# A two-layer hybrid decoder trunk: stage-ending projections tile by tile, with the norms between them

### Which function is being tuned?

```python
for i in range(2):
    u = rmsnorm(h, mix_norm_gain[i])
    fq, fk, fv, fg, hq, hf, hi, hg = split(u @ w_in[i])
    a_out = head_rmsnorm(forgetting_attention(fq, fk, fv, fg, ...), fox_out_gain[i])
    r_out = head_rmsnorm(hgrn2_recurrence(hq, hf, hi, ...), hgrn_out_gain[i]) * silu(hg)
    h = h + concatenate([a_out, r_out]) @ w_out[i]              # 1024 x 1024
    u = rmsnorm(h, ffn_norm_gain[i])
    if i == 0:
        h = h + (silu(u @ w_gate) * (u @ w_up)) @ w_down        # width 2816
    else:
        h = h + moe_swiglu(u, ...)                              # top 2 of 8 experts, width 3584
    u = rmsnorm(h, ple_norm_gain[i])
    h = h + (p[i] @ w_ple[i]) * sigmoid(u @ w_ple_gate[i])      # 1024 x 1024
return rmsnorm(h, final_norm_gain)
```

### What does the change do?

The output projections, the first FFN block and the gate projections run all chunks for tile 0 and then all for tile 1, and a chunk counts as consumed in the second pass. Norms run for one tile at a time, tile 0's transposes standing between tile 1's products. ScalarE takes the root straight from the sum, with its table loaded by an explicit instruction ahead; the last multiplication of the refinement goes into the scaling. x is loaded as two tiles and ahead of the gain rows, which ScalarE's queue now loads. The last FFN block works down by tiles. In the tail the last expert's result is added through four banks instead of one, between the two halves of the embedding, and the final norm goes by tiles. The diff, cut to its core, in the order SyncE, ScalarE, VectorE, TensorE:

```diff
         def _(sp):
-            sp.dma_start(h[:, :, :], x[0].rearrange("(t p) d -> p t d", p=P)).then_inc(x_in, 16)
...
+            for t in range(TT):
+                sp.dma_start(h[:, t, :], x[0, t * P:(t + 1) * P, :]).then_inc(x_in[t], 16)
...
-            def norm(k, ready, c):
-
-                if k > 0:
-                    hi_upto(c + 2)
-                for t in range(TT):
-                    ready(t)
-                    nc.scalar.activation(sqrow[t], h[:, t, :], ACT.Square, accum_out=ssq[:, t:t + 1]).then_inc(sq_done, 1)
-                root(ms, ry, ry_ready, (ms_ready, k + 1))
-                if k == 0:
-                    hi_upto(c + 1)
-                if k < 3 * DEPTH and k != MOE_NORM:
-                    hi_parts(TURN_NORM[k])
-                if k == 0:
-                    hi_upto(c + 2)
+            def norm(k, t):
+
+                nc.scalar.activation(un[:, t, :], h[:, t, :], ACT.Square, accum_out=ssq[:, t:t + 1]).then_inc(sq_done, 1)
+                act.wait_ge(sq_done, k * TT + t + 1)
+                nc.scalar.activation(ry[:, t:t + 1], ssq[:, t:t + 1], ACT.Sqrt, bias=eps[:, :], scale=1.0 / D).then_inc(ry_ready, 1)
...
-            norm(1, lambda t: act.wait_ge(h_ready[1], 2 * TT), STATIC.index(("out", 0, 1, 1)))
+            out0 = STATIC.index(("out", 0, 0, 0))
+            nc.scalar.preload_act_table(ACT.Sqrt)
+            hi_upto(out0 + 5)
+            act.wait_ge(h_ready[1], 2)
+            norm(1, 0)
+            hi_upto(out0 + 6)
+            hi_parts(TURN_NORM[1], 0)
+            hi_upto(out0 + 7)
+            act.wait_ge(h_ready[1], 4)
+            norm(1, 1)
+            nc.scalar.preload_act_table(ACT.Silu)
+            hi_upto(out0 + 8)
+            hi_parts(TURN_NORM[1], 1)
             load_wfg(1)
...
-            ple(1, lambda t: None, gate_in, NSTATIC)
-            norm(6, lambda t: act.wait_ge(h_ready[6], 2 * TT), NSTATIC)
+            nc.scalar.preload_act_table(ACT.Sqrt)
+            for t in range(TT):
+                act.wait_ge(hacc, n_items * 4 + (2 * t + 3))
+                norm(5, t)
+            hi_parts(TURN_NORM[5], 0)
+            hi(LEAD, n_items)
+            hi_parts(TURN_NORM[5], 1)
+            nc.scalar.preload_act_table(ACT.Sigmoid)
+            gate(1, 0, 0, first_gate[1], 1)
+            gate(1, 0, 1, first_gate[1], 2)
+            nc.scalar.preload_act_table(ACT.Sqrt)
+            act.wait_ge(h_ready[6], 2)
+            norm(6, 0)
+            nc.scalar.preload_act_table(ACT.Sigmoid)
+            for n in range(2):
+                gate(1, 1, n, consumed, n_items * EXP_LOADS + (NSTATIC + 3 + 2 * n))
+            nc.scalar.preload_act_table(ACT.Sqrt)
+            act.wait_ge(h_ready[6], 4)
+            norm(6, 1)
...
-
-                norm_stats(MOE_NORM)
+            def norm_root(k, t):
+
+                c = slice(t, t + 1)
+                dve.wait_ge(sq_done, k * TT + t + 1)
+                V.tensor_scalar(ms[:, c], ssq[:, c], 1.0 / D, EPS, ALU.mult, ALU.add).then_inc(dchain, 1)
+                chain[0] += 1
+                dve.wait_ge(ry_ready, k * TT + t + 1)
+                link(V.reciprocal(ry[:, c], ry[:, c]))
+                link(V.scalar_tensor_tensor(rt[:, c], ry[:, c], ry[:, c], ms[:, c], ALU.mult, ALU.mult))
+                link(V.tensor_scalar(rt[:, c], rt[:, c], -0.5, 1.5, ALU.mult, ALU.add))
+
...
             mixer(0)
-            norm(1)
+            out0 = STATIC.index(("out", 0, 0, 0))
+            lo_upto(out0 + 3)
+            dve.wait_ge(first_out[0], 1)
+            add_to_h(0, 0, bank(0), h_ready[1])
+            lo_upto(out0 + 4)
+            dve.wait_ge(first_out[0], 2)
+            add_to_h(0, 1, bank(2), h_ready[1])
+            norm(1, 0)
+            lo_upto(out0 + 5)
+            gains(TURN_NORM[1], 0, norm_rows(1))
+            dve.wait_ge(consumed, done(("out", 0, 0, 1)))
+            add_to_h(1, 0, bank(1), h_ready[1])
+            lo_upto(out0 + 6)
+            dve.wait_ge(consumed, done(("out", 0, 1, 1)))
+            add_to_h(1, 1, bank(3), h_ready[1])
+            norm(1, 1)
+            lo_upto(out0 + 7)
+            gains(TURN_NORM[1], 1, norm_rows(1))
...
-            for j in range(4):
-                add_expert(n_items, j)
-            dve.wait_ge(hacc, n_items * 4 + 5)
-            ple(1, lambda: [lo(k, n_items) for k in range(LEAD, len(TAIL))], lambda n: None)
-
-            norm_stats(6)
-            dve.wait_ge(fgain_in, 16)
-            for t in range(TT):
-                link(V.tensor_scalar(fout[:, t, :], h[:, t, :], ry[:, t:t + 1], None, ALU.mult))
-                V.tensor_tensor(fout[:, t, :], fout[:, t, :], fgain, ALU.mult).then_inc(out_ready, 1)
+            for n in range(2):
+                add_last(0, n)
+            norm(5, 0)
+            for n in range(2):
+                add_last(1, n)
+            gains(TURN_NORM[5], 0, norm_rows(5))
+            norm(5, 1)
+            lo(LEAD, n_items)
+            gains(TURN_NORM[5], 1, norm_rows(5))
+            for t in range(TT):
+                for n in range(2):
+                    add_ple(1, t, n)
+                norm_root(6, t)
+                link(V.tensor_tensor(ry[:, t:t + 1], ry[:, t:t + 1], rt[:, t:t + 1], ALU.mult))
+                dve.wait_ge(fgain_in, 16)
+                V.scalar_tensor_tensor(fout[:, t, :], h[:, t, :], ry[:, t:t + 1], fgain, ALU.mult, ALU.mult).then_inc(out_ready, 1)
...
+            def one_tile(o, w, t, hf, nk):
+
+                wh, wl = w
+                s = slice(t * P, (t + 1) * P)
+                for k in range(nk):
+                    kk = hf * HALF + k
+                    last = product(o, uTh[:, kk, s], uTl[:, kk, s], wh[:, k, :], wl[:, k, :], start=kk == 0, stop=kk == KT - 1)
+                return last
+
...
                 pe.wait_ge(mix_ready[l], 2 * TT)
                 for t in range(TT):
                     transposes(t)
+                pe.wait_ge(uT_ready, 4 * TURN_MIX[l] + 2)
+                for n, hf in QUARTERS:
+                    last = one_tile(bank(2 * n), arrived(("out", l, n, hf)), 0, hf, HALF)
+                    if hf == 1:
+                        last.then_inc(first_out[l], 1)
                 pe.wait_ge(uT_ready, 4 * TURN_MIX[l] + 4)
-                for n in range(2):
-                    for hf in range(2):
-                        both_tiles([bank(2 * n + t) for t in range(TT)], arrived(("out", l, n, hf)), hf, HALF)
...
+                for n, hf in QUARTERS:
+                    one_tile(bank(2 * n + 1), arrived(("out", l, n, hf)), 1, hf, HALF).then_inc(consumed, 1)
+                    if (n, hf) == (0, 1):
+                        norm(3 * l + 1, 0)
...
+            def gated(l, chunk_in, turn_next):
+
+                ready = split_before(TURN_NORM[3 * l + 2])
+                pe.wait_ge(uT_ready, ready + 2)
+                for n, hf in QUARTERS:
+                    last = one_tile(bank(4 + n), chunk_in(1 + 2 * n + hf), 0, hf, HALF)
+                    if hf == 1:
+                        last.then_inc(first_gate[l], 1)
+                    if (n, hf) == (0, 0):
+                        norm(3 * l + 2, 1)
+                pe.wait_ge(uT_ready, ready + 4)
+                for n, hf in QUARTERS:
+                    one_tile(bank(6 + n), chunk_in(1 + 2 * n + hf), 1, hf, HALF).then_inc(consumed, 1)
+                    if (n, hf) == (1, 0):
+                        turn_next()
 
...
+            for t in range(TT):
+                pe.wait_ge(uT_ready, split_before(TURN_NORM[1]) + 2 * t + 2)
+                for kind, b0 in (("fg", 0), ("fu", 2)):
+                    for hf in range(2):
+                        last = one_tile(bank(b0 + t), arrived((kind, 0, 0, hf)), t, hf, HALF)
+                        if t == 1:
+                            last.then_inc(consumed, 1)
+                    if t == 0 and kind == "fg":
+                        norm(1, 1)
+            for r in range(1, FFR - 1):
+                pe.wait_ge(ffsil, 2 * r)
                 gate_up("fg", r, 0)
...
+            L = FFR - 1
+            pe.wait_ge(ffsil, 2 * L)
+            for t in range(TT):
+                last = one_tile(bank(t)[:, 0:NC // 2], arrived(("fg", 0, L, 0)), t, 0, KT)
+                if t == 0:
+                    turn_hidden(L - 1)
+            last.then_inc(consumed, 1)
+            pe.wait_ge(ffT_ready, 2 * (L - 1) + 2)
+            both_tiles([bank(2 + t)[:, 0:NC // 2] for t in range(TT)], arrived(("fu", 0, L, 0)), 0, KT)
+            for t in range(TT):
+                for hf in range(2):
+                    w = arrived(("fd", 0, L - 1, hf))
+                    for c in range(2):
+                        last = down_part(w, t, 2 * hf + c, c, ffT, False, False)
+                    if t == 1:
+                        last.then_inc(consumed, 1)
+                    if t == 0 and hf == 0:
+                        turn_hidden(L)
+                if t == 1:
+                    norm(2, 0)
+                pe.wait_ge(ffT_ready, 2 * L + t + 1)
```

(149 more changed lines are left out.)

313 lines of the change are left out of this document (177 added, 136 removed).

### What did one profiled run look like?

The page is one execution under the profiler, slowest core; times in us unless marked ns, Lnnn a source line. Parts: engine busy times, 40 slices in busy tenths (PEclk is TensorE's granted clock), DMA queues, the critical chain, the costliest instruction groups (busy, mean ns, idle before and its releaser), DMA issues.

```text
span 1706.9 us, 21438 instructions
## 1 busy us (share of the span) xinstructions
PE 1582.4 (93%) x8127; PEld 1336.9 (78%) x8127; DVE 1289.7 (76%) x1084; ACT 1018.1 (60%) x853; POOL 14.5 (1%) x35
## 2 busy tenths in 40 slices
PE   5997799998799778999999999999999999999975
PEld 5986688886698667888888888888888888888864
DVE  5976444445597656898888988889889888988863
ACT  4546243434354625667767777677776767677642
POOL 3000000000000000000000000000000000000000
PEclk9998899999899888999999999999999999999987
DMA  8430355554344035999999999999999999999930
GB/s 249 149 125 24 109 195 193 178 180 138 101 149 137 24 105 201 369 378 328 373 370 327 377 339 359 374 342 357 374 345 356 374 339 358 377 335 365 374 133 25
DMA packets 203166, 439.70 MB, mean 258 GB/s; under 512 B 12072, under 2 KB 31088, under 8 KB 203120
## 3 DMA queue, kind: packets, MB, share of 16 engines
q1 hardware_dynamic: 197040, 437.32, 72.6%
q10 hardware_dynamic: 6080, 1.74, 0.5%
HBM read 437.98 MB, written 1.05 MB: 257 GB/s over the span
## 4 chain that ended last, share of the span: by engine, by line
PE 85%; DVE 10%; ACT 3%; issue 1%; ACTq 0%; POOL 0%; DVEq 0%; POOLq 0%
PE bank L1192 25%; PE bank L1194 25%; PE bank L1193 25%; PE bank L1469 2%; DVE wlo L753 2%; PE bank L1500 1%; PE bank L1187 1%; PE bank L1265 1%; DVE uTl L803 1%; ACT work L502 1%; PE bank L1482 1%; PE bank L1483 1%; ACT work L579 0%; DVE work L798 0%; PE bank L1328 0%
## 5 line engine op out<-in xcount | busy, mean ns | idle before, releaser
L753 DVE TENSOR_TENSOR wlo<-raw,whi 128x2048 fp32r<-128x2048 f32 x415 | 935.0, 2287 | 129.4 <-ACT whi L672 92.8
L672 ACT ACTIVATE whi<-raw 128x2048 fp32r<-128x2048 f32 x341 | 633.0, 1910 | 20.2 <-DMA raw<-in_w_exp_down_dram 11.3
L1192 PE MATMUL bank<-whi,uTh 128*128 128x512 f32 (+1 forms) x1312 | 518.6, 395 | 18.0 <-DVE uTl L803 17.0
L1194 PE MATMUL bank<-whi,uTl 128*128 128x512 f32 (+1 forms) x1312 | 511.2, 390 | 0.0
L1193 PE MATMUL bank<-wlo,uTh 128*128 128x512 f32 (+1 forms) x1312 | 510.9, 389 | 0.0
L1192 PEld LDWEIGHTS bank<-whi,uTh 128*128 128x128 f32 x1312 | 248.8, 190 | 69.2 <-DVE uTl L803 14.6
L1194 PEld LDWEIGHTS bank<-whi,uTl 128*128 128x128 f32 x1312 | 248.6, 189 | 52.0
L1193 PEld LDWEIGHTS bank<-wlo,uTh 128*128 128x128 f32 x1312 | 249.1, 190 | 49.0
L1192 PE MATMUL bank<-whi,hTr 128*128 128x512 f32 x552 | 217.3, 394 | 7.0 <-DVE hTr L979 4.4
L1193 PE MATMUL bank<-wlo,hTr 128*128 128x512 f32 x552 | 216.5, 392 | 0.0
L1194 PE MATMUL bank<-whi,hTr 128*128 128x512 f32 x552 | 216.2, 392 | 0.0
(11 more groups left out here) (215 smaller groups left out, 1135.7 us busy)
## 6 DMA issues: line engine op xcount, KB each, us to landing
raw<-in_w_exp_gate_dram SPq DMA_DIRECT2D x112, 1024.0 KB, 5.2
raw<-in_w_exp_up_dram SPq DMA_DIRECT2D x112, 1024.0 KB, 5.2
raw<-in_w_exp_down_dram SPq DMA_DIRECT2D x112, 1024.0 KB, 5.0
raw<-in_w_in_dram SPq DMA_DIRECT2D x28, 1024.0 KB, 5.4
raw<-in_w_ffn_gate_dram SPq DMA_DIRECT2D x11, 1024.0 KB, 5.2
raw<-in_w_ffn_up_dram SPq DMA_DIRECT2D x11, 1024.0 KB, 5.1
raw<-in_w_ffn_down_dram SPq DMA_DIRECT2D x11, 1024.0 KB, 4.9
raw<-in_w_out_dram SPq DMA_DIRECT2D x8, 1024.0 KB, 5.0
```

What stands on the lines that cost most here:

```text
L672: nc.scalar.activation(whi[:, s % SPLIT, :], raw[:, s % RAW, :], ACT.Copy).then_inc(hi_a, 1)
L753: return V.tensor_tensor(wlo[:, n % RAW, :], raw[:, n % RAW, :], whi[:, n % SPLIT, :].bitcast(F32), ALU.subtract).then_inc(lo_ready, 1)
L1192: T.matmul(o, sth, mvh, start=start, stop=False)
L1194: return T.matmul(o, stl, mvh, start=False, stop=stop)
```

### How long did it take before?

| what | us |
|---|---|
| time, median of 3 runs | 1723.66 (1721.26 to 1723.95) |
| span of the profiled execution | 1706.9 |
| the profiled execution: TensorE busy / VectorE busy / ScalarE busy | 1582.4 / 1289.7 / 1018.1 |
| from 385.0 to 410.0, the FFN's end, embedding and norm: TensorE busy | 18.07 of 25.0 |
| from 617.4 to 652.3, norm, router and first gather: TensorE busy | 17.29 of 34.9 |
| from 652.3 to 1632.0, the expert loop: TensorE busy | 979.70 of 979.7 |
| from 1632.0 to 1653.4, the last expert's sum: TensorE busy | 13.26 of 21.4 |

### What was predicted before the run?

TensorE was taken to set the time, with the expert loop untouched and gains only in the joints where it waits. Terms summed to 49.5 us off; 4.5 kept back left 45, hence 1679 us, range 1667 to 1694.

### What happened to the run time?

Change in run time: -3.3%.

The kernel after takes 1663.93 us (median of 4; 1662.04 to 1664.51) against 1723.81 us (1721.26 to 1724.01) for the kernel before, timed together: 59.9 us less, ratio 0.9669 with a 95% interval of 0.9641 to 0.9697. The forecast was 1679 us with a range of 1667 to 1694; the way was right, the size too small. The profiled span fell by less, from 1706.9 to 1662.7 us, by 44.2 us, so 15.7 us of the gain are not in this pair of traces.

A forecast was written before the change was run, and what follows sets the result against it.

The forecast's parts named there:

- mixers' ends: Behind each mixer, TensorE waits 7.00 us for both tiles' splits; starting on tile 0 was to save 2 us, twice.
- the joint into the second mixer: First gate to second mixer, 15.60 us long; tile 1's chain stays open as the mixer needs both tiles; 6 us off.
- start: Kernel's start, 22.30 us: losing two table loads and the doubled chain was to take 5 us off.
- first layer (2 + 10.5 + 5 + 6): Savings in us: mixer's end 2, joint behind first output projection 10.5, around FFN's end 5, joint into second mixer 6.
- router joint (2 + 2): 2 us off behind the second mixer, and 2 off the router's joint, where two weight splits now stand in the way.
- tail ahead of and under the last gate: Separate banks, embedding under the last expert's split and one-tile norm shorten the 13.70 us joint and stretch ahead by 12.
- end: After the last product, 14.60 us remain; one tile less and the table load early were to take 5 us off.
- kept back: 4.5 us held back from the summed savings for weight splits now standing in the norms' queues.
- the first joint: Behind the first output projection, 12.70 us: each tile's norm runs under the other tile's or FFN products; 10.5 us off.
- the FFN's end: Around the FFN's end, where TensorE works 18.07 of 25.0 us, 5 us were to come off.
- The route to a slower kernel: Tile-wise stages hold four weight chunks, six split buffers run dry; some 12 us wait in five stages, 1735 us; slower: chance 0.03.

### Why was the prediction too small?

The change made the kernel 59.9 us faster (1723.81 to 1663.93 us), against 45 forecast. The main cause: TensorE no longer waits between the stages of the first layer, and waits less at the tail, and so keeps the upper clock in the products behind. From the first output projection to the last gate product, before and after (from:to, length, busy time of TensorE, of its weight loads, of VectorE, ScalarE and GpSimd, granted clock, DMA share, GB/s):

```profile
167.00:433.50 266.50, 247.36 (x1136) 205.55 (x1136) 129.04 (x110) 99.77 (x89) 0.00 (x0) 0.96 0.51 163
```

```profile
173.00:412.50 239.50, 239.47 (x1144) 200.75 (x1144) 136.73 (x127) 110.81 (x102) 0.00 (x0) 1.00 0.55 179
```

That is 27.0 us: 19.1 us of waits, and 7.9 us because the same products run faster. (The stretch after also holds 8 transposes that stood in the next joint before.) The first layer as a whole gave 31.6 us, and the tail with the end 20.3 us.

The forecast, term by term, against the pair of traces (us; mixers' ends and the joint into the second mixer counted with the layer they stand in):

| stretch | forecast | traces |
|---|---|---|
| start | -5 | +3.5 |
| mixer 0 / mixer 1 | 0 / 0 | +5.3 / +1.9 |
| first layer (2 + 10.5 + 5 + 6) | -23.5 | -31.6 |
| router joint (2 + 2) | -4 | -4.1 |
| experts | 0 | +1.2 |
| tail ahead of and under the last gate | -12 | -15.2 |
| end | -5 | -5.1 |
| kept back | +4.5 | |
| sum | -45 | -44.1 |

- **The step that failed was to price each joint by its wait alone, read from one short execution.** The prediction said that the granted clock falls in the joints, but its sum has no term for the products that then run slow. In the stretch shown above it took 15.5 us off (10.5 for the first joint, 5 around the FFN's end); the traces gave 27.0. With dummy products put into the waits of the kernel before, and no dependence removed, the same stretch took 257.9 us, 8.6 less than in the trace before, and the kernel fell from a median of 1717.37 to 1701.47 us. So filling the waits took 15.9 us of slow products off the median execution.
- **That cost differs between executions, and the trace before shows one in which it was smaller.** Its span was 1706.9 us. Run again unchanged, the kernel took 1714.29 to 1724.10 us, with the span 1.7 to 1.8 us below the time. A second trace has TensorE busy for 1593.2 us instead of 1582.4, with the same 8127 products: 10.8 us more, in a span 10.3 us longer. Behind the same wait of 3.67 us, the same 96 gate products took 22.08 us at a granted clock of 1.00 in one execution and 24.51 us at 0.89 in the other. The prediction took what it had read in a short execution off the time of long ones, 1723.66 us, and the products that ran slow in those were not in its sum. The Trainium skill, page TensorE: Matmul & The Clock Gate, section "HAM oscillation — how this bites in real kernels", says that a long idle gap of TensorE drops its clock to the lower level and that the restart is paid at each gap. The traces agree for the joint of 12.70 us behind the first output projection, with 0.64 before and 1.00 when filled; behind the 3.67 us at the gate it was paid in one execution and not in the other.
- **The near agreement with the traces in the table's last line is chance**: misses of both signs cancel in it. And part of the 59.9 us is the draw: against the medians of the kernel before in ten and in eight later executions, 1719.20 and 1717.37 us, the gain is 53 to 55 us, still 8 to 10 more than forecast.
- **The overlap of norms and products was right.** The first joint was priced at 10.5 us. With its norm alone put back behind the products, and the short chain kept, the kernel took 1673.37 us, 9.4 us more, and TensorE waited 5.58 us there again.
- **The mixers' ends came out near the 2 us forecast for each, from a row that was misread.** The 7.00 us there were called a wait; TensorE works for 3.63 of them on transposes. From the first transpose to the first product behind the first mixer it went from 6.82 to 4.15 us, 2.7 less, as the wait for the splits shrank, and as much behind the second. In TensorE's list at the first mixer's end, before and after:

```profile
167.00 0.78 PE L1192 MATMUL bank<-whi,uTh 128*128 128x512 f32 x1 [3.19 <-DVE uTl L803]
```

```profile
173.03 0.50 PE L1316 MATMUL bank<-whi,uTh 128*128 128x512 f32 x1 [0.66 <-DVE uTl L858]
```

- **The joint into the second mixer was priced too high**, at 6 us. From the last gate product to the mixer's first it went from 15.9 to 13.2 us, 2.7 us less. VectorE still does a weight split of 2.29 us ahead of tile 1's last add; the prediction kept 4.5 us back for such splits in all joints together.
- **The start was wrong in sign**: 5 us less were forecast and 3.5 us more came. The router's weights and the gate biases, which ScalarE's queue loaded at the start of the kernel before, had moved behind seven weight chunks in SyncE's, and VectorE waited 6.18 us for them. With these loads issued behind the first chunk the kernel took 1658.89 us, 5.0 us less, and the start was as long as before the change. The sum left the move out. The size is rough: in four traces with the late loads the start takes 37.5 to 39.7 us, against 36.2 before.
- **The tail was priced well, 17 us for 20.3.** With the tail's order put back to both tiles the kernel took 1668.47 us, 4.5 us more; by the trace 3.4 of 5.5 us lie ahead of the last gate product's multiplication and 2.1 behind. The larger part of the tail's gain must then lie in the separate banks and the early embedding, which is a difference, not a run.
- **The shorter chain is a small part.** Undone everywhere, with the order by tiles kept, it raised the median by 2.4 us, with executions that overlap those of the kernel after, and the open chains by 6.2 us in the trace. The table load that it moves aside is 1.28 us. The Trainium skill, page ScalarE: Activation LUTs, section "What ACT_TABLE_LOAD costs", gives the same figure for the load itself, and a drain of about 1.38 us with it; in the lists of two runs the load starts 0.01 us behind the instruction before it, and no drain shows.
- **The route to a slower kernel did not open.** Chunks held through tile 0's pass were to starve the split buffers, with waits of some 12 us in each of five stages, given as 1735 us (1723.66 - 49.5 + 60 is 1734). TensorE waits for no weight split from 173.0 to 412.5 us, nor in the second layer's output projection, nor in the tail.

What stays open: why mixer 0, whose instructions the change hardly touches, took 5.3 us more. It takes 122.6 us in all three traces of the kernel before, and 1.9 to 5.3 us more in all five of the kernel after and its variants. Most of it is clock: the longest stretch of the mixer, 2.7 us longer, ran at 0.94 instead of 1.00, and the last, 1.7 us longer, at 0.50 instead of 0.78. What lowers the clock there is not shown. Mixer 1, 1.9 us longer in this pair, runs from 122.6 to 126.0 us over the traces with no order by kernel.

### What carries over to other kernels?

Price a joint by its wait and by the products behind it: in the kernel before the granted clock was 0.64 in a joint of 12.70 us, and filling such waits alone was worth 15.9 us, so the slow products that follow belong to the joint's cost. Compare the profiled execution with the timed ones before summing from it; a trace that is 15 us shorter than the times is already telling of a cost that it does not show. When small loads are moved behind large ones, look for the first instruction that waits on them.

### What did the runs show of the hardware?

Executions of one unchanged kernel on one core differed by 15 us (spans of 1706.7 to 1722.3 us), with the granted clock, 0.960 down to 0.949. The kernel after kept within 2.5 us, but in four executions of one set, in which the kernel before kept within 2.8; with its waits filled by dummy products the kernel before kept within 5.4 us, in a set in which it spread over 12.4 unfilled.

One mixer stretch, with nearly the same number of products, took 55.00 us of the kernel before and 57.70 us of the kernel after (busy time by stretch: from:to, length, TensorE, its weight loads, VectorE, ScalarE, GpSimd, granted clock, DMA share, GB/s):

```profile
72.00:127.00 55.00, 54.23 (x426) 46.13 (x428) 44.88 (x49) 23.34 (x21) 0.00 (x0) 1.00 0.40 134
```

```profile
75.60:133.30 57.70, 57.13 (x424) 48.97 (x426) 44.82 (x48) 23.04 (x20) 0.00 (x0) 0.94 0.39 128
```

TensorE is busy nearly throughout in both, with granted clocks of 1.00 and 0.94: an engine that looks full may still be running slower. Products whose result nobody reads, 8475 product records instead of 8127 in all, made the kernel before 15.9 us faster.
